# Loading the first two x and weight tiles of a hybrid encoder layer in smaller pieces

**Profiler page.** How to read it: one execution, slowest core, us unless ns; L and a number is a source line. 1 busy time by engine, 2 the same in 40 slices (tenths; PEclk the granted TensorE clock), 3 DMA queues, 4 the chain that set the end, 5 groups by cost and what they waited for, 6 DMA issues and landing times.

```text
span 772.8 us, 6791 instructions; the slowest of 8 cores (768.0 to 772.8 us)
## 1 busy us (share of the span) xinstructions
PE 571.2 (74%) x2654; PEld 306.1 (40%) x2654; DVE 359.5 (47%) x615; ACT 142.2 (18%) x187; POOL 192.3 (25%) x165
## 2 busy tenths in 40 slices
PE   5999999999999999997850465554555555455765
PEld 4775666777778869544410111111111111111111
DVE  3984675452124432455599993443333433333101
ACT  4846453421214111112100000000000000000101
POOL 0110011000000000003436568543444435334000
PEclk9999999999999999999865566656565666665699
DMA  8998766999988889998999999999999999999994
GB/s 262 329 340 257 217 194 190 307 290 293 251 263 247 198 245 336 332 327 268 315 330 337 334 340 332 338 335 333 335 338 325 340 337 340 330 337 338 335 342 164
DMA packets 32722, 231.85 MB, mean 300 GB/s; under 512 B 3681, under 2 KB 3825, under 8 KB 5041
## 3 DMA queue, kind: packets, MB, share of 16 engines
q0 software_dynamic: 19152, 137.37, 52.9%
q1 hardware_dynamic: 13250, 93.61, 39.8%
q10 hardware_dynamic: 288, 0.43, 0.2%
HBM read 230.87 MB, written 0.52 MB: 299 GB/s over the span
## 4 chain that ended last, share of the span: by engine, by line
PE 43%; DVE 21%; another core or an unknown queue 17%; DMA 12%; issue 3%; ACT 2%; POOL 0%; SPq 0%; DVEq 0%; POOLq 0%; ACTq 0%
DMA ring<-peer_u,vbuf 6%; PE psum L796 6%; DVE ring L1611 5%; DVE late L1611 5%; PE psum L1161 5%; PE psum L736 3%; DMA ring<-peer_v,vbuf 3%; PE psum L738 3%; PE psum L737 3%; PE psum L818 3%; DVE ring_more L1611 3%; DMA ring<-x_t 2%; PE psum L807 2%; PE psum L768 2%
## 5 line engine op out<-in xcount | busy, mean ns | idle before, releaser
L1161 PE MATMUL psum<-ring,late 128*64 128x512 f32 x328 | 126.6, 919 | 128.3 <-DMA ring<-peer_v,vbuf 86.4
L1161 PEld LDWEIGHTS psum<-ring,late 128*64 128x64 f32 x328 | 28.0, 190 | 227.9 <-DMA ring<-peer_v,vbuf 136.8
L1611 DVE SCALAR_TENSOR_TENSOR late<-late 128x2048 f32<-128x2048 f32 x27 | 61.7, 2290 | 71.7 <-DMA late<-peer_u,vbuf 71.7
L491 POOL DMA_INDIRECT ring<-peer_v,vbuf x41 | 62.3, 1519 | 97.8 <-PE psum L1161 63.6
L1182 DVE TENSOR_TENSOR w_parts<-ring,w_parts 128x2048 fp32r<-128x2048 f32 x23 | 52.7, 2292 | 56.3 <-ACT w_parts L503 56.1
L1611 DVE SCALAR_TENSOR_TENSOR ring<-ring,late 128x2048 f32<-128x2048 f32 x23 | 52.5, 2290 | 54.8 <-DMA ring<-peer_u,vbuf 54.8
L1161 PE MATMUL psum<-ring_more,late 128*64 128x512 f32 x112 | 39.9, 854 | 25.5 <-DMA ring_more<-peer_v,vbuf 25.4
L697 ACT ACTIVATE vbuf<-vbuf 128x16 f32<-128x16 f32 x4 | 0.9, 216 | 294.4 <-DVE late L1611 268.7
L503 ACT CAST w_parts<-ring 128x2048 fp32r<-128x2048 f32 x24 | 45.6, 1900 | 41.7 <-PE psum L753 17.7
L736 PE MATMUL psum<-act,w_parts 128*128 128x512 f32 (+1 forms) x128 | 49.2, 384 | 0.0
L738 PE MATMUL psum<-act,w_parts 128*128 128x512 f32 (+1 forms) x128 | 46.5, 363 | 0.0
(11 more groups left out here) (254 smaller groups left out, 897.6 us busy)
## 6 DMA issues: line engine op xcount, KB each, us to landing
ring<-weights SPq DMA_DIRECT2D x68, 1024.0 KB, 11.1
late<-weights SPq DMA_DIRECT2D x7, 1024.0 KB, 11.5
ring<-x_tok SPq DMA_DIRECT2D x4, 1024.0 KB, 9.3
ring_more<-weights SPq DMA_DIRECT2D x4, 1024.0 KB, 16.8
ring<-x_t SPq DMA_DIRECT2D x3, 1024.0 KB, 19.9
ring<-weights SPq DMA_DIRECT2D x2, 512.0 KB, 9.5
ring<-gate_w SPq DMA_DIRECT2D x1, 1024.0 KB, 27.3
late<-sub_keys POOLq DMA_DIRECT2D x1, 1024.0 KB, 12.2
```

Source lines behind the costliest of these rows:

```text
L491: pool.indirect_dma_start(buffer(n), None, peer_u if what == "u" else peer_v, bass.IndirectOffsetOnAxis(experts[:, r:r + 1], 0)).then_inc( ...
L1161: last = nc.tensor.matmul(psum[OWN * e:OWN * (e + 1), H_BANKS[i]], spread[:, b % 2, k], v_rows[:, BLOCK * c:BLOCK * (c + 1)], start=False, ...
L1611: nc.vector.scalar_tensor_tensor(out=row, in0=row, scalar=1.0, in1=n2, op0=ALU.mult, op1=ALU.mult, accum_out=dots[:, r:r + 1]).then_inc(s_ ...
```

**Timings so far.**

| | before |
|---|---|
| median of 3 runs | 773.86 us (773.32 to 774.22) |
| the profiled execution | 774.56 us, its span 772.8 us |
| spans of the eight cores | 768.0 to 772.8 us |
| TensorE busy, 0 to 10 us | 1.22 us, DMA share 0.77, 174 GB/s |
| TensorE busy, 10 to 21 us | 10.55 us, DMA share 1.01, 348 GB/s |
| TensorE busy, 21 to 31 us | 9.55 us, VectorE 9.03, ScalarE 9.80 |
| TensorE busy, 42 to 60 us | 17.02 us |
| TensorE busy, 80 to 120 us | 40.00 us, DMA share 0.70, 203 GB/s |
| TensorE busy, 500 to 600 us | 54.49 us, DMA share 0.99, 333 GB/s |

**Task.**

```python
def rms_norm(x, g):
    y = x * lax.rsqrt(jnp.mean(x * x, axis=-1, keepdims=True) + EPS)
    return y * g
...
h = x + hybrid_mixer(rms_norm(x, norm1_g), w_in, ..., w_out)
x = h + peer_ffn(rms_norm(h, norm2_g), peer_w_q, peer_sub_keys, peer_u, peer_v)
out = rms_norm(x, final_norm_g)
...
# hybrid_mixer begins with
proj = jnp.einsum('bsd,de->bse', h, w_in)     # 2048 -> 4 GLA and 3 attention parts
```

**Modification.** x tile 0 and weight tile 0 arrive as four quarters each, by turns, and tile 1 of both as two halves each, weights first. ScalarE, VectorE and TensorE wait for, split and multiply each piece by itself. The loads behind them are as before. The squares of x tile 0 and their addition stay behind the features of tile 1, and the table of constants is still issued behind tile 0's casts.

```diff
-            for i in range(2):
-                c, w = slice(FIRST_HALF * i, FIRST_HALF + D // 2 * i), slice(D // 2 * i, D // 2 * (i + 1))
+            for i in range(QUARTER):
+                c, w = slice(KD + BLOCK * i if i else 0, KD + BLOCK * (i + 1)), slice(BLOCK * i, BLOCK * (i + 1))
                 sp.dma_start(x_first_t[:, c], x_first[:, c]).then_inc(s_first_x[i], 16)
                 sp.dma_start(buffer(0)[:, w], weights[0, :, w]).then_inc(s_first_w[i], 16)
-            for n in range(1, FIRST_GATHER):
+            for i in range(2):
+                c = slice(D // 2 * i, D // 2 * (i + 1))
+                sp.dma_start(buffer(SECOND_W)[:, c], weights[1, :, c]).then_inc(s_second_w[i], 16)
+                sp.dma_start(buffer(SECOND_X)[:, c], x_t[0, :, c]).then_inc(s_second_x[i], 16)
+            for n in range(WHOLE_LOADS, FIRST_GATHER):
...
             nc.scalar.activation(a_r, ones[:, 0:1], ACT.Copy)
+            for i in range(QUARTER):
+                eng.wait_ge(s_first_x[i], 16)
+                features_hi(i)
+                eng.wait_ge(s_first_w[i], 16)
+                c = slice(BLOCK * i, BLOCK * (i + 1))
+                nc.scalar.copy(w_hi[:, 0, c], buffer(0)[:, c]).then_inc(s_first_hi, 1)
+            eng.dma_start(const[:, :], table).then_inc(s_table, 16)
             for n in range(2):
-                eng.wait_ge(s_first_x[n], 16)
+                c = slice(D // 2 * n, D // 2 * (n + 1))
+                eng.wait_ge(s_second_w[n], 16)
+                nc.scalar.copy(w_hi[:, 1, c], buffer(SECOND_W)[:, c]).then_inc(s_w_hi, 1)
+                eng.wait_ge(s_second_x[n], 16)
                 for i in (2 * n, 2 * n + 1):
-                    features_hi(i)
-                eng.wait_ge(s_first_w[n], 16)
-                for i in (2 * n, 2 * n + 1):
-                    c = slice(BLOCK * i, BLOCK * (i + 1))
-                    nc.scalar.copy(w_hi[:, 0, c], buffer(0)[:, c]).then_inc(s_first_hi, 1)
-            eng.dma_start(const[:, :], table).then_inc(s_table, 16)
-            for i in range(1, XT):
+                    features_hi(QUARTER + i)
+            squares(0)
+            for i in range(2, XT):
                 split(i)
...
                     between(m, i)
+                    if m == 1 and i % 2 == 0:
+                        pe.wait_ge(s_w_lo, 1 + i // 2)
                     if m < XT:
                         pe.wait_ge(s_act_lo, k + 1)
...
+            for i in range(QUARTER):
+                dve.wait_ge(s_first_x[i], 16)
+                features_lo(i)
+                dve.wait_ge(s_first_w[i], 16)
+                dve.wait_ge(s_first_hi, i + 1)
+                c = slice(BLOCK * i, BLOCK * (i + 1))
+                nc.vector.tensor_tensor(w_lo[:, 0, c], buffer(0)[:, c], w_hi[:, 0, c].bitcast(F32), ALU.subtract).then_inc(s_first_lo, 1)
             for n in range(2):
-                dve.wait_ge(s_first_x[n], 16)
+                dve.wait_ge(s_second_w[n], 16)
+                dve.wait_ge(s_w_hi, n + 1)
+                c = slice(D // 2 * n, D // 2 * (n + 1))
+                nc.vector.tensor_tensor(w_lo[:, 1, c], buffer(SECOND_W)[:, c], w_hi[:, 1, c].bitcast(F32), ALU.subtract).then_inc(s_w_lo, 1)
+                dve.wait_ge(s_second_x[n], 16)
                 for i in (2 * n, 2 * n + 1):
-                    features_lo(i)
...
+                    features_lo(QUARTER + i)
+            add_squares(0)
+            for i in range(2, XT):
                 rest(i)
```

More of the change, by code:

```diff
@@ L145, in turn_of_features @@
     return LOADS.index(("x", i))
-FIRST_HALF = KD + D // 2
+SECOND_W, SECOND_X = 1, 2
+WHOLE_LOADS = 3
 FIRST_GATHER = len(LOADS)
@@ L198, in load_before, with parts_made @@
     return next((i for i in range(n - 1, -1, -1) if place_of(i) == place_of(n)), None)
+def parts_made(m):
+    return SPLIT.index(m) + 1
 def uses(n):
-    first = FIRST_GATHER if n >= FIRST_GATHER else 1
+    first = FIRST_GATHER if n >= FIRST_GATHER else WHOLE_LOADS
     return sum(place_of(i) == place_of(n) for i in range(first, n + 1))
@@ L343, in layer @@
         s_gather = [sem(f"s_gather{n}") for n in range(FIRST_ONCE)]
-        s_first_x, s_first_w = [[sem(f"{name}{i}") for i in range(2)] for name in ("s_first_x", "s_first_w")]
+        s_first_x, s_first_w = [[sem(f"{name}{i}") for i in range(QUARTER)] for name in ("s_first_x", "s_first_w")]
+        s_second_x, s_second_w = [[sem(f"{name}{i}") for i in range(2)] for name in ("s_second_x", "s_second_w")]
         s_first_hi, s_first_lo = sem("s_first_hi"), sem("s_first_lo")
@@ L418, in place_free @@
                 elif m in SPLIT:
-                    eng.wait_ge(s_w_lo, SPLIT.index(m))
+                    eng.wait_ge(s_w_lo, parts_made(m))
                 else:
@@ L956, in tile @@
             def tile(m):
-                if m in SPLIT[1:]:
-                    pe.wait_ge(s_w_lo, SPLIT.index(m))
+                if m in SPLIT[2:]:
+                    pe.wait_ge(s_w_lo, parts_made(m))
                 before(m)
@@ L1173, in rest @@
                 w = SPLIT.index(m)
-                dve.wait_ge(s_w_hi, w)
+                dve.wait_ge(s_w_hi, parts_made(m))
                 if m == M_GATE:
@@ L1286, in features_lo @@
                     scalar=gains_of(k), in1=act_hi[:, k].bitcast(F32), op0=ALU.mult, op1=ALU.subtract).then_inc(s_act_lo, 1)
-            for n in range(2):
-                dve.wait_ge(s_first_x[n], 16)
-                for i in (2 * n, 2 * n + 1):
-                    features_lo(i)
[L1292 to L1297, removed]
+            for i in range(QUARTER):
[5 more added lines that the diff above has]
+                nc.vector.tensor_tensor(w_lo[:, 0, c], buffer(0)[:, c], w_hi[:, 0, c].bitcast(F32), ALU.subtract).then_inc(s_first_lo, 1)
+            for n in range(2):
+                dve.wait_ge(s_second_w[n], 16)
[3 more added lines that the diff above has]
+                dve.wait_ge(s_second_x[n], 16)
+                for i in (2 * n, 2 * n + 1):
+                    features_lo(QUARTER + i)
+            add_squares(0)
+            for i in range(2, XT):
                 rest(i)
```

**Forecast.** TensorE was taken to bound the opening 340 us, DMA gathers the stretch behind 360 us. TensorE passing line 989 some 1.2 us earlier, with 0.1 taken off for small pieces, gave 773.9 less 1.1, 772.8 us, range 770.8 to 774.6.

**After the run.** Change in run time: +0.35%.

The changed kernel takes 776.68 us (median), the kernel before 774.10 us in the same comparison; the ratio is 1.0035, with a 95% interval of 1.0025 to 1.0045. It is slower by 2.6 us. The profiled execution took 775.77 us, with spans of 767.6 to 774.0 us.

A forecast was written before the change was run, and what follows sets the result against it.

The forecast's parts named there:

- the landing of x tile 1 stays at 19.8 us: Opening loads: the last half of x tile 1 lands at 19.8 us, as the whole tile did, behind the same bytes.
- its strongest way to slower: Second half of x tile 1 lands 2 us after 19.8, chain begins about 0.7 later, kernel 774.6 us; slower overall: chance 0.14.
- TensorE begins 2.5 us earlier: First matmul: quarters of tile 0 shorten the 7.9 us wait for the first weights, so TensorE starts some 2.5 us earlier.
- TensorE's lead is lost again: TensorE waits for tile 2, then at line 989 for VectorE's squares; it passes there some 1.2 us earlier, not 2.5.
- two feature operations in place of four shorten this chain by 1.3 us: Behind x tile 1's last half only two feature operations remain, half of 2.57 us, so squares and their addition come 1.3 earlier.
- the rest of the chain stays as it was: VectorE's chain from first addition (24.19 us before) to last squares (43.39) stays, in slightly altered order.
- a shift of the opening moves the end by as much: Gathers behind 360 us keep the DMA engines 0.99 busy; an earlier opening starts them, and ends the kernel, earlier by as much.

**Why the prediction was wrong.**

It said 772.8 us, 1.1 us faster, in a range of 770.8 to 774.6. The kernel takes 776.7 us, 2.6 us slower than the kernel before.

**The main cause of the slowdown.** The pieces that the change cuts out of a weight or x tile have rows of 2 or 4 KB at a pitch of exactly 8,192 bytes, and those are fetched slowly. A 2 KB row took a DMA engine 0.43 us between 3 and 7 us, where with 64 more bytes from row to row (a pitch of 8,256) it took 0.13 in the same stretch. By 20 us 4.62 MB had arrived in place of 5.08 (means over the cores), and the last part of x tile 1 came at 21.9 us where the whole tile had come at 19.5. With the same pieces laid out contiguously the rate from 3 to 7 us rose from 83 to 225 GB/s, and with rows only 64 bytes longer to 230, and the last part of x tile 1 came at 20.2 and 21.1 us. So the cause of the late data is shown. In time, the changed kernel took 1.0035 (1.0025 to 1.0045) and 1.0046 (1.0033 to 1.0060) of the kernel before in two comparisons. With contiguous pieces alone it took 1.0023 (1.0009 to 1.0036), with longer rows alone 1.0016 (1.0006 to 1.0027). Over all compared executions the mean core ended 0.7 and 1.3 us later than in the kernel before with these two, and 2.4 us later in the changed kernel. So the pitch cost a part of the 2.6 us. How large a part is not fixed, as some of these intervals overlap and the runs come from different chips.

**That the landing of x tile 1 stays at 19.8 us, as the bytes ahead of it are the same: this is the step that failed.** Equal bytes did not take equal time. The prediction had this as its strongest way to slower, at 2 us of delay and 774.6 us, and gave slower a chance of 0.14. The delay was 2.3 us on average and 3.7 between the slowest cores (23.45 against 19.79). Its price for the delay was too low as well: with 1.3 us taken off for the shorter chain, a delay of 2.3 us should cost 1.0, and the sum of squares came 1.7 us later on average. Between the two slowest cores 3.7 less 1.2 is 2.4 at the first addition, and the sum of squares came 2.8 us later. There was a faint sign in the trace before: from 3 to 7 us it moved 193 GB/s, with weight halves cut at the same pitch, and 407 from 12 to 15 us, with whole tiles. But most of that gap was not the pitch: contiguous pieces too moved no more than 225 from 3 to 7 us.

**That TensorE begins 2.5 us earlier** failed for the same reason. TensorE began 0.7 us earlier on average; the first quarter of the weights was there no sooner than half of them had been. With contiguous pieces it began 3.9 us earlier, so the idea was right for data that comes in time.

**That TensorE's lead is lost again, since the chain of the squares on VectorE bounds it,** held on six of eight cores, which still waited 0.4 to 1.9 us at the sum of squares (the slowest 1.7). On the other two TensorE itself was late, behind a fall of its clock at 31 to 32 us. The step held also with contiguous pieces, where TensorE began 3.9 us earlier: the sum of squares moved by 0.3 us only (47.7 against 48.0).

**That two feature operations in place of four shorten this chain by 1.3 us** held to a tenth: from the landing to the first addition it took 3.17 us in place of 4.40. That the rest of the chain stays as it was missed by 0.4 us: from the first addition to the last squares it took 19.60 us in place of 19.20 (46.22 less 26.62, and 43.39 less 24.19).

**That a shift of the opening moves the end by as much** held up to the first gather and is only roughly borne out behind it. From the sum of squares to the first gather it is 308.2 us in both kernels, wherever the clock does not fall. On average the first gather came 1.6 us later in one profiled execution of the changed kernel and 2.3 us later in a second. Over 6 executions of the changed kernel and 13 of the kernel before on one chip, the mean core ended 2.4 us later (767.9 against 765.5) and the slowest 3.3 us later (770.7 against 767.4). The time is that of the slowest core, so it lost more than the mean shift; what drives the cores apart is open.

**What the prediction left out** is that a lead which ends in a wait can cost more than it brings. With contiguous pieces three cores had their granted clock halved, from 48 to 50 us on, behind 1.8 to 1.9 us of waiting at the sum of squares, and needed 309.8 to 311.4 us to the first gather in place of 308.2. In one profiled execution of each, the changed kernel has such falls too, at 31 to 32 us on three cores and at 49 us on one, and the kernel before has one, at 50 us on one core. When with contiguous pieces the waits ahead of the third weight tile and of the sum of squares were filled with five matmuls each, no core fell there, and the ratio to the kernel before was 1.0005 (0.9996 to 1.0015), against 1.0046 (1.0033 to 1.0060) for the changed kernel on the same chip.

That a fall follows from the waits is thus supported by one execution of each kernel, and its share in the 2.6 us of the changed kernel was not measured by itself.

Even so mended, the change brings nothing that can be measured. With contiguous pieces x tile 1 landed at 20.2 to 20.4 us, 0.7 to 0.9 us later than in the kernel before, which used up most of the 1.2 us that the shorter chain gave; where this last delay comes from was not tried. And with the waits filled, two cores had their clock halved at 20 to 21 us, behind an unfilled wait of 2.2 us for x tile 1, and reached the sum of squares 1.5 us after the other six.

The Trainium skill, page "DMA: Bandwidth & Descriptors", section "Latency and other measured facts", reports that copies between HBM tensors slow down when the row pitch is a large power of two, from 207 GB/s at 512 KiB to 103 at 4 MiB, with contiguous tiles as one remedy, and infers, unverified, that the rows fall on the same memory channels. The runs here agree that such a pitch can be slow, for parts of rows and at a far smaller pitch: 83 GB/s at 8,192 bytes against 225 with contiguous pieces. That page of the Trainium skill also reports, at 4 MiB, that 192 bytes of padding brought nothing back; at 8,192 bytes here 64 bytes did (230 GB/s), and the measurement decides. The reason in the memory was not measured here either.

**What to carry to other kernels.**

Before a load is cut into pieces, look at where the rows of a piece lie: a quarter of the columns of a tile with power-of-two rows can arrive no sooner than half the tile, as it did here (8.64 us against 8.69). Contiguous pieces, or rows at another pitch, removed that delay in these runs. Compare the time of one packet of equal size between two transfers of the trace (share x engines x stretch / packets); it tells such a case apart from one of small packets. And an engine that starts earlier is worth what the next wait leaves of it: find that wait first, and what the longer idle time will do to the clock behind it.

**What the runs showed of the hardware.**

- Rows of 2 KB at 8,192 bytes ran at 0.43 us a packet and engine from 3 to 7 us, with one microsecond at only 6 GB/s while the engines counted as 34% busy. In the same stretch rows of 2 KB at 8,256 bytes ran at 0.13 us and contiguous ones at 0.16. The halves of tile 1, 4 KB at 8,192 bytes, held the rate from 12 to 15 us at 232 GB/s, where contiguous halves ran at 331 and whole tiles at 407.
- The engine that issues transfers was held up with them: two issues took 2.44 and 2.37 us in place of 0.43. One of 3.01 us stands in the kernel before as well.
- A wait of 1.75 us on TensorE was followed by 7 us at half the clock (21 matmuls in place of 36), and the first gather then came 311.4 us after the sum of squares in place of 308.2. A longer wait at the same place, 1.88 us on core 2 of the changed kernel, was not followed by a fall, so the length of one wait does not decide it alone.
